# A hybrid decoder layer on eight cores: another order of loads, constant products and early vector work at the start of the kernel

### What is the reference?

```python
def rms_norm(x, g):
    y = x * lax.rsqrt(jnp.mean(x * x, axis=-1, keepdims=True) + EPS)
    return y * g

def swiglu_ffn(h, w_in, w_out):
    gate, up = jnp.split(h @ w_in, 2, axis=-1)
    return (jax.nn.silu(gate) * up) @ w_out

# x: 1 x 1024 x 1024, float32; w_in: 1024 x 5632; w_out: 2816 x 1024
x = x + 0.5 * rms_norm(swiglu_ffn(rms_norm(x, ffn1_pre_g), ffn1_w_in, ffn1_w_out), ffn1_post_g)
x = x + rms_norm(token_mixer(rms_norm(x, mix_pre_g), ...), mix_post_g)   # gated linear attention and a causal convolution
x = x + 0.5 * rms_norm(swiglu_ffn(rms_norm(x, ffn2_pre_g), ffn2_w_in, ffn2_w_out), ffn2_post_g)
```

### What was edited?

The constant products: ten products of a constant tile of 128 columns before the first block, and four each behind its first two products; nobody reads them. The array of x by feature lies in memory in the order of its parts, so that a part of two tiles is read in rows of 4 KB instead of 2 KB. The up weights of block 0 are loaded behind all of x's first half, and the identity behind the first part of its second half; the convolution's taps are loaded much later. VectorE scales the up weights in two halves, and behind all sums of the first half's squares; it writes the first diagonal when one sum of the second half's squares is done, before three, and the second diagonal ahead of the second quarter's norm. In block 2, form S4 is rounded right behind S1 and its rest is taken by GpSimd, before by VectorE; VectorE adds up the hidden rows of pair 0 behind the sums of block 3.

```diff
-FRONT_W2 = ("S2", "S1", "A11", "A12", "S3", "S4", "A22")
+FRONT_W2 = ("S2", "S1", "S4", "A11", "A12", "S3", "A22")
...
-        E = at("E_front", 100, [P, 2, HALF])
+        E = [at(f"E_front{half}", kb, [P, HALF]) for half, kb in enumerate((202, 204.75))]
...
# sync: load_xt
-                sp.dma_start(XT[:, xt_piece(half, a), a % 4:a % 4 + b - a, :],
-                             xt_c_in[half, a:b, :, :].rearrange("k p t -> p k t")).then_inc(xt_in[half][part], 16)
+                sp.dma_start(XT[:, xt_piece(half, a), a % 4:a % 4 + b - a, :].rearrange("p k t -> p (k t)"),
+                             xt_c_in[half, a * P * HALF:b * P * HALF].rearrange("(p n) -> p n", p=P)).then_inc(xt_in[half][part], 16)
...
                         sp.dma_start(masks_f[:, :, :], masks_c).then_inc(tables_in, 16)
+                        sp.dma_start(cw[:, :], taps_c).then_inc(tables_in, 16)
...
             load_xt(0, 3)
+            load_xt(0, 4)
             sp.dma_start(W0[:, 1, :, :].rearrange("p k n -> p (k n)"), w1_c[0, 1, :, :]).then_inc(up_full[0], 16)
-            load_xt(0, 4)
+            load_xt(1, 0)
             sp.dma_start(ident[:, :], ident_c).then_inc(ident_in, 16)
-            for part in range(len(XT_PARTS[1])):
+            for part in range(1, len(XT_PARTS[1])):
                 load_xt(1, part)
             gate_raw(1, 1)
             up_raw(1, 1)
             pair_raw(2, 0)
-            sp.dma_start(cw[:, :], taps_c).then_inc(tables_in, 16)
...
# TensorE: raw_block
-                    elif k == 0:
-                        pe.wait_ge(w0_ready, 3)
+                    elif k % 4 == 0:
+                        pe.wait_ge(w0_ready, 3 + k // 4)
                     last = pe.matmul(dst, W0[:, up, k, :], XT[:, xt_piece(half, k), k % 4, :],
                                      start=(k == 0), stop=(k == KT - 1))
+                    if up == half == 0 and k < 2:
+                        stir(4)
                 last.then_inc(p_done, 1)
+
+            def stir(count):
+
+                for _ in range(count):
+                    pe.matmul(BANK["W"][1][:, 0:P], ones_m[:, :], ones_m[:, :], start=True, stop=True)
...
                 pe.wait_ge(const_set, 2)
+                stir(10)
                 raw_block(0, 0, "X")
...
# ScalarE: first_front
                 form("S1", 2, 0)
+                form("S4", 2, 0)
                 xt_fill("T2")
...
                 copy_p1(2, 0)
+                form("A22", 2, 0, None, products_done(1, "U11"))
                 xt_fill("T4")
+                hidden_pair(2, 0, 3, None, False)
+                act.wait_ge(o_stored, 32)
                 act.wait_ge(s_part, 4)
-                act.wait_ge(e_stored, 16)
-                form("S4", 2, 0)
-                form("A22", 2, 0, None, products_done(1, "U11"))
-                act.wait_ge(o_stored, 32)
-                hidden_pair(2, 0, 3, None, False)
                 hidden_pair(3, 1, 4)
...
# VectorE: first_front
-                for k in range(1, 6):
+                for k in range(1, 8):
                     xsq_add(0, k)
                 dve.wait_ge(up_full[0], 16)
-                w0_scale(2)
-                xsq_add(0, 6), xsq_add(0, 7)
+                w0_scale(2), w0_scale(3)
                 x_eps_add(0)
-                for k in range(1, 4):
-                    xsq_add(1, k)
+                xsq_add(1, 1)
                 dve.wait_ge(ident_in, 16)
                 x_diagonal(0)
-                for k in range(4, 8):
+                for k in range(2, 8):
                     xsq_add(1, k)
-                xt_norm("B11")
+                xt_norm("B11", range(2))
                 x_eps_add(1)
+                xt_norm("B11", range(2, 4))
+                x_diagonal(1)
                 xt_norm("B21")
-                x_diagonal(1)
                 g_scale(0)
...
-                dve.wait_ge(form_lo, forms_done(2, "S1"))
+                dve.wait_ge(form_lo, forms_done(2, "S4"))
                 form_rest("A11")
...
                 xt_sum("T4")
-                dve.wait_ge(x_lo, fills_of("T3") + 4)
-                hidden_sums(0, (E[:, 0, :], E[:, 1, :]), range(4), (sb1[:, 1, :], u3[:, 1, :]))
                 take(2, 0, "U4")
-                form_rest("S4")
+                form_rest("A22")
                 take(2, 0, "C11")
                 xt_rest("T4")
-                form_rest("A22")
                 dve.wait_ge(o_stored, 32)
                 dve.wait_ge(e_stored, 16)
                 sums(3, 1, 1)
+                dve.wait_ge(x_lo, fills_of("T3") + 4)
+                hidden_sums(0, (E[0][:, :], E[1][:, :]), range(4), (sb1[:, 1, :], u3[:, 1, :]))
                 hidden_pair(2, 0, False, 3)
...
# GpSimd: first_front
-                form_rest("S2", 2, 0), form_rest("S1", 2, 0)
+                form_rest("S2", 2, 0), form_rest("S1", 2, 0), form_rest("S4", 2, 0)
```

More of the change, by code:

```diff
@@ L609, in hidden_phase @@
                 pair_raw(3, 1)
-                store_even(0, E[:, 1, :])
+                store_even(0, E[1][:, :])
                 store_odd_front()
@@ L2122, in w0_scale @@
             def w0_scale(i):
-                up, k = ((0, slice(0, 4)), (0, slice(4, 8)), (1, slice(0, 8)))[i]
+                up, k = ((0, slice(0, 4)), (0, slice(4, 8)), (1, slice(0, 4)), (1, slice(4, 8)))[i]
                 w = W0[:, up, k, :]
@@ L2154, in g_scale, with xt_norm @@
                 TT_((sb1, u3)[half][:, 0, :], BANK["XZ"[half]][0], x_row[:, half, :], ALU.mult).then_inc(g_scaled, 1)
-            def xt_norm(form):
+            def xt_norm(form, ks=range(4)):
                 half, k0 = int(form[2]) - 1, 4 * (int(form[1]) - 1)
@@ L2162, in xt_norm @@
                     dve.wait_ge(p_done, products_done(0, "U00"))
-                for k in range(4):
+                for k in ks:
                     x = XT[:, XT_PIECE[form], k, :]
@@ L2201, in raw_hidden @@
                 dve.wait_ge(p_done, products_done(0, f"U0{half}"))
-                TT_(E[:, half, :], BANK["YW"[half]][0], buf, ALU.mult).then_inc(hid_ready, 1)
+                TT_(E[half][:, :], BANK["YW"[half]][0], buf, ALU.mult).then_inc(hid_ready, 1)
             def pair_hidden(half):
@@ L2921 @@
         window = padded[:, (c + 1) * P:(c + 1) * P + SEQ]
-        by_feature = window[0].reshape(TT, P, D)[::-1].reshape(2, HALF, KT, P).transpose(0, 2, 3, 1)
-        per_core.append({"in_x": np.ascontiguousarray(window), **shared, "c_xt": np.ascontiguousarray(by_feature)})
+        by_feature = window[0].reshape(TT, P, D)[::-1].reshape(2, HALF, KT, P).transpose(0, 3, 2, 1)
+        by_part = np.stack([np.concatenate([by_feature[half, :, a:b, :].reshape(-1) for a, b in parts])
+                            for half, parts in enumerate(XT_PARTS)])
+        per_core.append({"in_x": np.ascontiguousarray(window), **shared, "c_xt": np.ascontiguousarray(by_part)})
     order = ["in_x"] + [f"in_{n}" for n in INPUTS] + ["c_w1", "c_pieces", "c_conv", "c_rank", "c_xt", "c_cols", "c_taps", "c_ident", "c_masks", "c_tri"]
```

### Where does the old version spend its time?

How to read it: one execution, slowest core, us unless ns; L and a number is a source line. 1 busy time by engine, 2 the same in 40 slices (tenths; PEclk the granted TensorE clock), 3 DMA queues, 4 the chain that set the end, 5 groups by cost and what they waited for, 6 DMA issues and landing times. The chain is left out here.

```text
span 1029.1 us, 12667 instructions; the slowest of 8 cores (1025.6 to 1029.1 us)
## 1 busy us (share of the span) xinstructions
PE 1011.7 (98%) x4616; PEld 832.8 (81%) x4616; DVE 772.0 (75%) x1077; ACT 498.7 (48%) x687; POOL 255.0 (25%) x203
## 2 busy tenths in 40 slices
PE   6999999999999999999999999999999999999997
PEld 2588888888888888887888888888898898778886
DVE  5998755765755665578667779757979989999783
ACT  4553333333333233244443468557677347867671
POOL 0607555545454545300000054300000003010000
PEclk9999999999999999999999999999999999998887
DMA  9113432431531532598468779412373089999950
GB/s 267 69 52 113 123 116 70 133 118 56 146 111 52 154 103 64 145 277 244 149 204 260 208 240 276 160 41 82 123 256 113 1 287 324 334 346 346 338 190 21
DMA packets 49165, 172.68 MB, mean 168 GB/s; under 512 B 5456, under 2 KB 5968, under 8 KB 38352
## 3 DMA queue, kind: packets, MB, share of 16 engines
q1 hardware_dynamic: 49104, 171.88, 52.7%
HBM read 151.15 MB, written 20.71 MB: 167 GB/s over the span
## 5 line engine op out<-in xcount | busy, mean ns | idle before, releaser
L2723 POOL TENSOR_TENSOR ws<-pw,ws 128x512 fp32r<-128x512 f32 x80 | 118.6, 1485 | 114.8 <-ACT ws L1396 84.9
L2343 DVE TENSOR_TENSOR w_lo<-raw,w_hi 128x2048 fp32r<-128x2048 f32 (+1 forms) x64 | 142.0, 2253 | 4.0 <-ACT w_hi L1572 3.8
L1572 ACT ACTIVATE w_hi<-raw 128x2048 fp32r<-128x2048 f32 (+1 forms) x64 | 118.1, 1894 | 11.0 <-DMA raw<-c_pieces 8.1
L2723 POOL TENSOR_TENSOR ws<-s_sum,ws 128x512 fp32r<-128x512 f32 x59 | 77.1, 1315 | 84.2 <-ACT ws L1396 84.2
L1396 ACT ACTIVATE ws<-s_sum 128x512 fp32r<-128x512 f32 x60 | 36.7, 631 | 122.8 <-DVE s_sum L1929 72.1
L1396 ACT ACTIVATE ws<-pw 128x512 fp32r<-128x512 f32 x84 | 52.6, 630 | 77.6 <-PE PU L806 77.4
L1553 ACT ACTIVATE f_h<-f_raw 128x1024 fp32r<-128x1024 f32 x55 | 58.3, 1061 | 64.6 <-PE PG L907 24.6
L2053 DVE TENSOR_TENSOR f_l<-f_raw,f_h 128x1024 fp32r<-128x1024 f32 x55 | 68.5, 1250 | 26.4 <-ACT f_h L1553 26.3
L1952 DVE TENSOR_TENSOR u<-PU,u 128x512 f32<-128x512 f32 x40 | 27.6, 691 | 73.0 <-PE PU L806 73.0
L905 PE MATMUL PU<-f_h 128*128 128x512 f32 x176 | 68.8, 391 | 0.0
L907 PE MATMUL PU<-f_h,f_l 128*128 128x512 f32 x176 | 68.5, 389 | 0.0
(11 more groups left out here) (451 smaller groups left out, 2820.9 us busy)
## 6 DMA issues: line engine op xcount, KB each, us to landing
raw<-c_pieces SPq DMA_DIRECT2D x65, 1024.0 KB, 10.7
pw<-c_w SPq DMA_DIRECT2D x42, 512.0 KB, 6.8
f_raw<-f_d SPq DMA_DIRECT2D x77, 256.0 KB, 4.7
f_raw<-in_ffn_w_out SPq DMA_DIRECT2D x66, 256.0 KB, 6.5
f_d<-s_buf SPq DMA_DIRECT2D x11, 1024.0 KB, 6.3
raw_c<-c_conv SPq DMA_DIRECT2D x8, 1024.0 KB, 11.7
f_d<-hid SPq DMA_DIRECT2D x10, 512.0 KB, 2.6
XT<-c_xt SPq DMA_DIRECT2D x7, 512.0 KB, 11.3
```

What stands on the lines that cost most here:

```text
L1572: A(w_hi[PIECE_HI[p]][:, c], raw[PIECE_RAW[p]][:, c], ACT.Copy).then_inc(piece_hi, 1)
L2343: TT_(w_lo[r][:, c], raw[r][:, c], w_hi[h][:, c], ALU.subtract).then_inc(piece_lo, 1)
L2723: PT(ws[:, i, 1, :, :], form_source(name, par), ws[:, i, 0, :, :], ALU.subtract).then_inc(form_lo, 1)
```

### How long did it take before?

| | |
|---|---|
| time, median of 3 runs | 1031.01 us (1030.87 to 1031.78) |
| profiled execution: its time, span of its slowest core | 1030.85 us, 1029.1 us |
| spans of the eight cores | 1025.6 to 1029.1 us |
| busy: TensorE, VectorE, ScalarE, GpSimd | 98%, 75%, 48%, 25% |
| 10 to 15 us: share of the DMA engines, rate | 0.98, 340 GB/s |
| 15 to 20 us: share of the DMA engines, rate | 1.02, 285 GB/s |
| 20 to 25 us: share of the DMA engines, rate | 0.99, 358 GB/s |
| first matmul starts | 7.75 us |

### Faster or slower?

Change in run time: +0.2%.

| | before | changed |
|---|---|---|
| median of 22 runs each | 1031.62 us | 1033.49 us |
| ratio, with its 95% interval | | 1.002 (1.0012 to 1.0027) |
| profiled execution: its time, span of its slowest core | 1030.85, 1029.1 us | 1033.8, 1032.0 us |

The interval leaves out executions in which one die ran disturbed. The profiled execution shows what the ratio says: the slowest core, core 3 both times, is 2.9 us longer.

What follows compares the result with a forecast made beforehand. TensorE was taken to bound the kernel, waiting for data early on. About 1.4 us gained at the start, less 0.2 us for later losses, gave 1.2 us, so 1029.8 us, range 1028.5 to 1031.2.

Steps and rivals of the forecast that it cites:

- what is given back later: Up to block 2's form A11: VectorE may lose 1 us to GpSimd against 1.4 us slack; at most some 0.3 us lost.
- GpSimd's three subtractions: Ahead of form A11: GpSimd takes a third subtraction, about 1.7 us, behind two that took 3.39 us.
- 0.7 us earlier: VectorE's chain up to form A11 gains perhaps 0.7 us.
- The first 25 us: Kernel start: means 1.1 us earlier, plus 0.28 us of wait removed before the spread product; about 1.4 us gained.
- keeping its full pace: TensorE at the start: full pace from the beginning saves little, as the slower passes mostly came while x was awaited.
- The arrival: Last part of x's first half, loaded ahead of 512 KB of up weights (1.5 us of transfer), lands near 14 us.
- the 16.4 forecast: First block's sixteen passes with eight inserted products end near 16.4 us, so the means start then, 1.1 us earlier.
- counter-case: TensorE slows while idle before x; inserted products cost 3.4 us, first block ends near 18.4 us, kernel takes 1031.5 us.

### Why was the prediction wrong?

Forecast were 1029.8 us, a gain of 1.2 us, in a range of 1028.5 to 1031.2 us, with 0.06 for a loss of over 0.2%. Measured was a loss of 0.2% (1.0012 to 1.0027), 1033.49 against 1031.62 us.

**The main cause.** The change moves VectorE's sums of pair 0's hidden rows behind the sums of block 3's weights. They end near 87.8 us and not near 75.2. In the load queue's program their store stands ahead of the loads of block 4's weights, and the queue waits for it: these loads leave at 88.2 us and not at 80.0, land beside 1 MB of store and the next block's weights, VectorE waits 5.25 us for them with TensorE's banks not yet taken, and TensorE stands still for 2.66 us on the slowest core, for 0.3 to 2.7 us on all. On three cores the granted clock then fell to 0.50, which cost some 1.6 us more. With these two loads alone put ahead of that store, on a second chip, the wait was gone on all cores and the kernel took 0.999 of the kernel before (0.998 to 0.9999). With the later half of the change alone (the order of the forms of block 2 and the place of these sums, but not the new start), on a third chip, the wait was there on all cores, and the slowest of the four cores at full clock took 1018.5 us against 1015.8.

**The step that failed: what is given back later, "at most some 0.3 us".** The prediction looked only at VectorE's work between GpSimd's subtractions and block 2's first product. There it came close: TensorE starts block 2 as soon as the rest of form A11 is done, and loses 0.3 to 0.5 us at this point on every core. Two of the terms behind it were off: GpSimd's three subtractions were put at 5.1 us together and took 7.41, and the third one stretched a sum of VectorE from 2.29 to 3.19 us, and on core 3 VectorE came to its sums 0.7 us later and not 0.7 us earlier. But the prediction did not follow the four sums of pair 0 that the change moves, and put nothing for them. Who waits for them is no compute engine but the load queue. This term measured 2.66 us of wait on the slowest core, beside the 0.3 us that the prediction allowed for everything.

**The first 25 us: 1.4 us to gain.** The prediction counted on x arriving earlier and on TensorE keeping its full pace. The arrival was sized well: the last part of x's first half was to land near 14 us, and its squares start at 13.55, before at 15.22. On five cores the first means start at 15.6 to 16.2 us, near the 16.4 forecast, and block 2 starts 0.35 to 2.2 us earlier. On cores 2, 3 and 6 the prediction's counter-case came, that TensorE falls back to the slow pace between the constant products and x's arrival: idle for 2.0 to 2.1 us behind the constant products, it went down to a granted clock of 0.50 and ran most of the products put into the first block at half pace. The first block ended near 18.1 us on cores 3 and 6 and near 17.5 on core 2, where the counter-case said 18.4. On the five other cores the pause was 1.5 us or shorter. Block 2 starts 0.2 to 0.6 us later on cores 2, 3 and 6. The time is that of the slowest core, and so core 3 kept nothing of the front's gain. The Trainium skill, "TensorE: Matmul & The Clock Gate", Part 1, has the same two levels, 1.2 GHz by default and 2.4 GHz after activity. The trace agrees: the granted clock of these stretches is 0.50 or 1.00.

**What the front is worth.** With only the front changed (the loads, the constant products and VectorE's order at the start) the kernel took 0.9985 of the kernel before (0.9974 to 0.9996). By that ratio it is 1.5 us of 1031, with 0.4 to 2.7 us inside the interval, beside the 1.4 us of the prediction's sum. The agreement is in part luck: the sum did not count the cores that fell to the slow pace, which were three of eight in that trace as well.

**GpSimd slows VectorE.** The moved sums took 1.79, 1.78 and 1.66 us under GpSimd's subtractions, before 0.69 us each; the first one, which started just before GpSimd's work, took 0.69 us in both. That is 3.2 us of the 12.6 us by which the store is late. The Trainium skill, "GPSIMD Engine Reference", Specifications, lists GpSimd's memory interfaces as shared with VectorE, with contention where VectorE reads two operands from there. The trace agrees: these are such sums, and a sum of VectorE right behind them (87.71 us), which takes one of its operands from a bank, took 0.68 us beside GpSimd. It was not what cost the time: with the loads ahead of the store the sums took as long, and TensorE did not wait.

**Not tried:** x's rows of 4 KB against 2 KB by themselves, and the inner and the leading constant products one without the other. With the loads ahead of the store, the kernel without any constant product took 0.9995 of the kernel before (0.9984 to 1.0005), the one with ten 0.999 (0.998 to 0.9999), the one with twenty 0.9988 (0.9979 to 0.9998): their worth is not resolved. How much of the late landing of the two loads comes from leaving late, and how much from sharing the DMA engines with the store, was not separated either.

### What carries over to other kernels?

When work is moved later, list everything that waits for it, also the stores, and then read on in the program of the queue that holds such a store: what stands behind it moves too, needed or not. A wait that the profile puts down to an engine that had long been done asks for the product's other conditions; here the bank's take, behind a load. A wait can cost more than its own length, when the granted clock falls behind it. On eight cores a gain counts only if the slowest core has it, so read the front of all cores and not of one.

### What did the runs show of the hardware?

TensorE fell to the lower clock although it had been busy until shortly before. On core 3 ten products of 128 columns kept it busy from 1.02 to 5.61 us, x let it wait until 7.73, and from 9 to 12 us the granted clock was 0.50. In the four traces with ten such products (the changed kernel twice, the front alone, the loads ahead of the store) 9 of 32 cores fell to 0.50 in the first 18 us; with twenty, without the pause, none of eight. The pause tells most of them apart: of the 11 cores on which it was 1.86 us or longer, 8 fell; of the other 21, with 1.77 us or less, one did, at 12 us. The pause does not decide alone, as three cores kept the full clock behind 2.07 to 2.24 us, and one core of the later half alone, which has no constant product, fell too (0.50 from 12 to 15 us).

The wait near 100 us shows the same, behind some 90 us of work. In the changed kernel TensorE stood still there for 2.12 to 2.66 us on four cores, and on three of them the clock then fell to 0.50: on core 1 eight passes of 512 columns stood 0.43 us apart and not 0.23, which is 1.6 us on top of the wait of 2.45 us. Over the three traces with this wait (the changed kernel twice, the later half alone), the clock fell behind 6 of the 11 waits of 2.03 us or more and behind none of the shorter ones, up to 1.69 us.

Of two transfers of 512 KB that were issued 0.4 and 0.8 us behind a store of 1 MB, with the next ones 5 us behind them, the first was waited for until 95.81 us and the second until 98.74 us: some 7.6 and 10 us from issue, where the median of such loads in the kernel after was 5.8 us.
